# Trunk layer on eight cores: pool history in one padded load and store, gate rows and merge weights issued in another order, the sample job's state products in two separated pairs

**Profile.** The page is one execution under the profiler, slowest core; times in us unless marked ns, Lnnn a source line. Parts: engine busy times, 40 slices in busy tenths (PEclk is TensorE's granted clock), DMA queues, the critical chain, the costliest instruction groups (busy, mean ns, idle before and its releaser), DMA issues.

```text
span 1462.2 us, 27154 instructions; the slowest of 8 cores (1434.0 to 1462.2 us)
## 1 busy us (share of the span) xinstructions
PE 1235.3 (84%) x8920; PEld 656.2 (45%) x8920; DVE 727.9 (50%) x1509; ACT 553.0 (38%) x910; POOL 230.4 (16%) x188
## 2 busy tenths in 40 slices
PE   1467989998998989767795986999999999899993
PEld 0234545564655555423342443454444444344453
DVE  0467575686768677558352477532222221133445
ACT  4224344444535445223112654523323232523333
POOL 0014131332233133100452022100000000000000
PEclk9878778899999999979798998899999999999995
DMA  9942536272635536178888433422212112713212
GB/s 275 309 162 75 149 118 186 89 214 87 216 112 162 171 123 207 65 93 21 250 282 271 149 116 115 160 83 105 87 58 87 50 60 92 259 60 116 72 59 73
DMA packets 96358, 198.75 MB, mean 136 GB/s; under 512 B 21600, under 2 KB 46304, under 8 KB 85472
## 3 DMA queue, kind: packets, MB, share of 16 engines
q1 hardware_dynamic: 96224, 197.02, 44.9%
HBM read 151.92 MB, written 45.09 MB: 135 GB/s over the span
## 4 chain that ended last, share of the span: by engine, by line
PE 68%; DMA 11%; DVE 8%; issue 6%; ACT 5%; SPq 1%; DVEq 0%; ACTq 0%
PE PS L425 49%; PE PS L698 9%; PE PS L606 4%; DVE arena L916 3%; DMA arena<-wma 3%; DVE arena L917 2%; DMA arena<-wd 2%; DVE arena L973 2%; DMA arena<-wada 2%; DMA arena<-wo 1%; ACT arena L720 1%; DVE arena L922 1%; DMA arena<-xT 1%; PE PS L519 1%; DMA arena<-win 1%
## 5 line engine op out<-in xcount | busy, mean ns | idle before, releaser
L425 PE MATMUL PS<-arena 128*128 128x512 bf16 (+1 forms) x4320 | 889.0, 365 | 81.7 <-ACT arena L720 24.7
L425 PEld LDWEIGHTS PS<-arena 128*128 128x128 bf16 x4320 | 394.3, 101 | 512.8 <-issue 192.1
L916 DVE TENSOR_TENSOR arena<-arena,PS 128x512 bf16<-128x512 f32 (+3 forms) x230 | 174.5, 764 | 249.5 <-PE PS L425 221.2
L917 DVE SCALAR_TENSOR_TENSOR arena<-PS,arena 128x512 f32<-128x512 f32 (+2 forms) x146 | 98.6, 686 | 224.9 <-PE PS L698 103.1
L917 DVE SCALAR_TENSOR_TENSOR arena<-arena,PS 128x128 f32<-128x128 f32 (+1 forms) x336 | 135.1, 408 | 106.9 <-PE PS L468 40.7
L698 PE MATMUL PS<-arena 128*128 128x512 bf16 (+1 forms) x880 | 178.4, 364 | 1.3 <-DVE arena L916 0.7
L720 ACT ACTIVATE arena<-arena 128x2048 bf16<-128x2048 f32 (+3 forms) x68 | 103.8, 1530 | 127.9 <-DMA arena<-wma 58.9
L884 ACT ACTIVATE arena<-PS 128x512 f32<-128x512 f32 (+1 forms) x110 | 58.4, 532 | 210.4 <-PE PS L425 207.8
L698 PEld LDWEIGHTS PS<-arena 128*128 128x128 bf16 x880 | 81.6, 103 | 83.0 <-issue 10.3
L1321 POOL TENSOR_TENSOR arena<-arena 128x512 bf16<-128x512 bf16 (+1 forms) x40 | 42.7, 1066 | 395.1 <-DVE arena L917 276.8
L869 ACT ACTIVATE arena<-arena 128x512 bf16<-128x512 f32 (+1 forms) x80 | 44.8, 560 | 153.8 <-DVE arena L917 132.6
(11 more groups left out here) (71 smaller groups left out, 815.0 us busy)
## 6 DMA issues: line engine op xcount, KB each, us to landing
arena<-wada SPq DMA_DIRECT2D x24, 1024.0 KB, 8.3
arena<-wgu SPq DMA_DIRECT2D x22, 1024.0 KB, 5.0
arena<-win SPq DMA_DIRECT2D x18, 1024.0 KB, 7.2
arena<-gates SPq DMA_DIRECT2D x16, 1088.0 KB, 10.0
arena<-xT SPq DMA_DIRECT2D x8, 2048.0 KB, 15.1
gates<-arena SPq DMA_DIRECT2D x64, 256.0 KB, 5.9
arena<-wd SPq DMA_DIRECT2D x16, 704.0 KB, 4.6
arena<-wmb SPq DMA_DIRECT2D x16, 512.0 KB, 5.5
```

The lines of the kernel that those rows point to most:

```text
L425: i = e.matmul(out, lhsT=wv[:, k, col:col + 128], rhs=act[:, k, c0:c0 + n], start=k == 0, stop=k == kc - 1)
L916: TT = lambda out, in0, in1, op: e.tensor_tensor(out=out, in0=in0, in1=in1, op=op)
L917: STT = lambda out, in0, sc, in1, op0, op1: e.scalar_tensor_tensor(out=out, in0=in0, scalar=sc, in1=in1, op0=op0, op1=op1)
```

**Old kernel.**

- time, median of 3 runs: 1447.3 us (1445.98 to 1451.41)
- profiled execution: its time, and the span of its slowest core: 1463.78 us, 1462.2 us
- spans of the eight cores in it: 1434.0 to 1462.2 us
- granted TensorE clock, mean of a core: 0.911 to 0.935
- PE busy: 1235.3 us (84%)
- DVE busy: 727.9 us (50%)
- ACT busy: 553.0 us (38%)
- POOL busy: 230.4 us (16%)
- chain that ended last: PE 68%, DMA 11%, DVE 8%, issue 6%, ACT 5%

**Reference program.**

```python
def trunk_layer(x, c, pool_buf, hgrn_s, start, lb, ...):
    mod = jax.nn.silu(c) @ w_ada + b_ada
    sh1, sc1, g1, sh2, sc2, g2 = jnp.split(mod[:, None, :], 6, axis=-1)
    u = x * (1 + sc1) + sh1
    z = u @ w_in
    z_pool, z_q, z_f, z_i, z_og, z_ga, z_gb = jnp.split(z, ...)
    y_pool, new_buf = pool_mixer(z_pool, pool_buf, start, w_pool_grp, pool_scale)   # trailing-window means, 15 history rows
    y_hgrn, new_s = hgrn2_mixer(z_q, z_f, z_i, z_og, hgrn_s, lb, hgrn_norm_w)       # gated recurrence, 8 heads, chunks of 64
    merged = jax.nn.sigmoid(z_ga) * (y_pool @ w_a) + jax.nn.sigmoid(z_gb) * (y_hgrn @ w_b)
    x = layer_norm(ALPHA * x + g1 * (merged @ w_out), ln1_g, ln1_b)
    h = x * (1 + sc2) + sh2
    ffn = (jax.nn.silu(h @ w_gate) * (h @ w_up)) @ w_down
    x = layer_norm(ALPHA * x + g2 * ffn, ln2_g, ln2_b)
    return x, new_buf, new_s
```

**Modification.** Three things are changed together.

- The pool history comes in one load of a padded array ([128, 4, 16, 24], the host puts the 15 rows of history at 1..15 and zeros elsewhere) into four buffers that reuse the gate-spill buffers, and goes out in one store of the same shape; the host cuts it. Before, there were four loads and four stores of 15 of 24 elements, two buffers, and a memset.
- The weights of the first four merge units (mb0, mb1, ma0, ma1) are loaded ahead of the history and the gate rows and cast on GpSimd instead of ScalarE; ma2 and mb2 are loaded during the pool stage; gate row 0 has a buffer of its own and is loaded before the pool stage; from row 5 on, the weights of a unit go ahead of its rows; the `wo` weights go ahead of `gu`; the last ten merge products are five a and then five b instead of alternating; the first x tile for the output projection goes to the place of the pool results and is loaded after the last a product instead of after the last product.
- In the sample job the state products 0 and 1 stay where they were, and 2 and 3 come after the out-gate projection and a gate matmul of the same iteration.

```diff
@@ -86,6 +86,7 @@
         SPL = v3(carve(24, BF16), 3)
         wbf_off = apos[0]
         WBF = [carve(2048, BF16) for _ in range(NWB)]
+        tas_off = apos[0]
         TAS = [carve(512, F32) for _ in range(4)]
         STG = [None] * NSTG
         for i in reversed(range(2)):
...
@@ -142,7 +143,9 @@
         ZP = [carve(528, F32) for _ in range(3)]
         PA, PB = [carve(528, F32) for _ in range(2)]
         MT = [carve(512, BF16) for _ in range(4)]
-        ZPS = [v3(carve(16 * 24, F32), 16) for _ in range(2)]
+        ZPSA = carve_at(tas_off, 4 * 16 * 24, F32)
+        ZPS = [v3(ZPSA[:, g * 384:(g + 1) * 384], 16) for g in range(4)]
+        A0ROW = carve_at(mrg_off + 2 * 2 * NT, NT, F32)
         PAS, PBS = [v3(carve(16 * 24, F32), 16) for _ in range(2)]
         T16 = carve(16, F32)
         m_end = apos[0]
...
@@ -150,7 +153,7 @@
         GROW = [carve_at(ut_off + i * 4 * NT, NT, F32) for i in range(4)]
 
         x2_off = mrg_off + 34816
-        XR = [v3(carve_at(yhg_off, 4096, F32), 8), v3(carve_at(yhg_off + 16384, 4096, F32), 8), v3(carve_at(g_off, 4096, F32), 8)]
+        XR = [v3(carve_at(g_off, 4096, F32), 8), v3(carve_at(yhg_off, 4096, F32), 8), v3(carve_at(yhg_off + 16384, 4096, F32), 8)]
         RBQ = [carve_at(x2_off + 12288 + i * 1024, 512, BF16) for i in range(8)]
         TS1 = carve_at(x2_off + 12288 + 8192, 1024, F32)
 
...
@@ -332,14 +335,23 @@
 
 
         HQ = [("b", j, ti) for j in range(2) for ti in range(5)] + [("a", j, ti) for j in range(2) for ti in range(5)]
-        HQ += [(ab, j, ti) for j in range(2, 8) for ti in range(5) for ab in "ab"]
+        HQ += [(ab, j, ti) for j in range(2, 7) for ti in range(5) for ab in "ab"] + [(ab, 7, ti) for ab in "ab" for ti in range(5)]
         HX = {key: x for x, key in enumerate(HQ)}
         HBANK = [(0, 1, 2, 7)[x % 4] for x in range(10)] + [x % 8 for x in range(10, 80)]
         for x, (ab, j, ti) in enumerate(HQ):
             freed[UI[("m" + ab, j)]] = ("mg", x + 1)
         NTM = 8
-        tm_free = lambda x: x - 9 if x < 20 else 11 + (x - 20) // 2
+        MADD, tm_free = [], {}
+        for x in range(10, 80):
+            ab, j, ti = HQ[x]
+            if j < 2 or ab == "b":
+                MADD.append(x)
+                tm_free[x] = len(MADD)
+                if j >= 2:
+                    tm_free[HX[("a", j, ti)]] = len(MADD)
         ROWS = [("a", 0), ("a", 1)] + [(ab, j) for j in range(2, 8) for ab in "ab"]
+        GBUF = [A0ROW] + [GROW[(r - 1) % 4] for r in range(1, 14)]
+        GSEM = [("gl4", 16)] + [("gl%d" % ((r - 1) % 4), 16 * ((r - 1) // 4 + 1)) for r in range(1, 14)]
         zb = [("z", q) for q in range(8)] + [("h", 0), ("z", 8), ("z", 9), ("z", 10), ("h", 1), ("z", 11), ("z", 12), ("h", 2), ("z", 13)]
         zb += [("z", 14), ("z", 15), ("h", 3), ("z", 16), ("h", 4), ("z", 17), ("h", 5), ("z", 18), ("z", 19)] + [("h", x) for x in range(6, 10)]
         ZB, ypos = [], {zb.index(("z", min(19, y + 4 + y // 10))): y for y in range(13)}
...
@@ -455,21 +467,24 @@
                     m = e.matmul(PS[3][:, t_], lhsT=KT[i % 2][:, t_], rhs=Q2[i % 2][:, t_], start=True, stop=True)
                 m.then_inc(s["att"], 1)
 
-            def states(i):
+            def states(i, part):
                 h, t = HJ[i]
-                e.wait_ge(s["kc"], i + 1)
-                e.wait_ge(s["vt"], i + 1)
-                if i:
-                    e.wait_ge(s["st"], ST0[i])
-                    if h:
-                        e.wait_ge(s["sa"], 4 * h)
+                if part == 0:
+                    e.wait_ge(s["kc"], i + 1)
+                    e.wait_ge(s["vt"], i + 1)
+                    if i:
+                        e.wait_ge(s["st"], ST0[i])
+                        if h:
+                            e.wait_ge(s["sa"], 4 * h)
                 if t < 4:
+                    if part:
+                        return
                     for c in range(8):
                         e.matmul(PS[5 + c % 2][:, (c // 2) * 128:(c // 2 + 1) * 128], lhsT=KTT[(c % 2) * 64:(c % 2 + 1) * 64, c // 2, :],
                                  rhs=VT[i % 3][(c % 2) * 64:(c % 2 + 1) * 64, c // 2, :], start=True, stop=True).then_inc(s["kv"], 1)
                 else:
                     e.wait_ge(s["vx"], h + 1)
-                    for g in range(4):
+                    for g in (2 * part, 2 * part + 1):
                         if g >= 2:
                             e.wait_ge(s["sa"], 4 * h + g - 1)
                         e.matmul(PS[5 + g % 2][:, :], lhsT=KTT[g * 32:(g + 1) * 32, 0, :], rhs=VX[g * 32:(g + 1) * 32, :, :],
...
@@ -590,13 +605,15 @@
                 if i + 1 < NJ:
                     decay_in(i + 1)
                 if 0 <= it - 1 < NJ:
-                    states(it - 1)
+                    states(it - 1, 0)
                 if i < NJ:
                     bk = rbank("g", i)
                     unit_ready(UI[("v", h)])
                     mm8(bk[:, :n], vo, 128, UT, c0, n, s["pg"])
                 if gfill(it, 1) is not None:
                     gate_in(gfill(it, 1))
+                if 0 <= it - 1 < NJ:
+                    states(it - 1, 1)
                 if 0 <= it - 2 < NJ:
                     outs(it - 2)
                 if i < NJ:
...
@@ -817,9 +834,7 @@
                             e.wait_ge(s["po"], 5 * h)
                         e.activation(out=S0B, in_=S0, func=AF.Copy).then_inc(s["s0b"], 1)
 
-            done[0] = mb0
-            e.wait_ge(s["cast"], mb0)
-            cast_to(mb0)
+            done[0] = UI[("ma", 2)]
 
             def pool_evict(q):
                 g, ti = q // 5, q % 5
...
@@ -838,8 +853,8 @@
                     e.activation(out=ZP[zi % 3][:, 16:16 + n], in_=PS[5 + q % 2][:, :n], func=AF.Copy).then_inc(s["za"], 1)
                 else:
                     e.wait_ge(s["z"], q + 1)
-                    e.wait_ge(s["zsl%d" % (g % 2)], 16 * (g // 2 + 1))
-                    e.activation(out=ZPS[g % 2][:, :, 16:24], in_=s3(PS[5 + q % 2][:, 0:128]), func=AF.Copy).then_inc(s["za"], 1)
+                    e.wait_ge(s["zsl"], 16)
+                    e.activation(out=ZPS[g][:, :, 16:24], in_=s3(PS[5 + q % 2][:, 0:128]), func=AF.Copy).then_inc(s["za"], 1)
 
             def pool_scale(y):
                 g, (c0, n) = y // 5, TILES[y % 5]
...
@@ -850,8 +865,9 @@
             for k, (kind, x) in enumerate(ZB):
                 if kind == "z":
                     pool_evict(x)
-                    if x in (2, 4, 6):
-                        cast_to(mb0 + x // 2)
+                    if x == 19:
+                        e.wait_ge(s["cast"], UI[("ma", 2)])
+                        cast_to(UI[("mb", 2)])
                 elif kind == "y":
                     pool_scale(x)
             cast_to(UI[("wo", 3)])
...
@@ -1130,16 +1146,13 @@
             e.wait_ge(s["np"], 8)
             e.wait_ge(s["nps"], 16 * 8)
             e.wait_ge(s["s0s"], 16 * 8)
-            for i in range(2):
-                e.memset(ZPS[i], 0.0).then_inc(s["zs"], 1)
-
             def pool_windows(y):
                 g, ti = y // 5, y % 5
                 n = TILES[ti][1]
                 wdw = 2 << g
                 e.wait_ge(s["za"], y + 1)
                 M = MT[y % 4]
-                cur = ZPS[g % 2] if ti == 4 else ZP[(4 * g + ti) % 3]
+                cur = ZPS[g] if ti == 4 else ZP[(4 * g + ti) % 3]
                 Z = cur
                 for j in range(g + 1):
                     sh = 1 << j
...
@@ -1176,10 +1189,10 @@
                     gate, out = TB[j][:, c0:c0 + n], TB[j][:, c0:c0 + n]
                 else:
                     r = ROWS.index((ab, j))
-                    e.wait_ge(s["gl%d" % (r % 4)], 16 * (r // 4 + 1))
-                    gate, out = GROW[r % 4][:, c0:c0 + n], TM[x % NTM][:, :n]
+                    e.wait_ge(s[GSEM[r][0]], GSEM[r][1])
+                    gate, out = GBUF[r][:, c0:c0 + n], TM[x % NTM][:, :n]
                     if x >= 10 + NTM:
-                        e.wait_ge(s["mrg"], tm_free(x - NTM))
+                        e.wait_ge(s["mrg"], tm_free[x - NTM])
                 e.wait_ge(s["mg"], x + 1)
                 STT(out, gate, 1.0, PS[HBANK[x]][:, :n], ALU.add, ALU.mult).then_inc(s["tm"], 1)
 
...
@@ -1335,16 +1348,23 @@
                         sem, v = freed[BEFORE[w]]
                         e.wait_ge(s[sem], v)
                         e.tensor_copy(out=wslot(w)[:, :nel], in_=STG[stg_slot[w]][:, :nel]).then_inc(s["cast"], 1)
+            for w in range(mb0, UI[("ma", 2)]):
+                nel = units[w][1]
+                e.wait_ge(s["stg%d" % stg_slot[w]], 16 * stg_cnt[w])
+                e.wait_ge(s["cast"], w)
+                sem, v = freed[BEFORE[w]]
+                e.wait_ge(s[sem], v)
+                e.tensor_copy(out=wslot(w)[:, :nel], in_=STG[stg_slot[w]][:, :nel]).then_inc(s["cast"], 1)
             e.wait_ge(s["s0s"], 16 * 8)
-            for x in range(10, 80):
+            for x in MADD:
                 ab, j, ti = HQ[x]
```

(60 more changed lines are left out.)

**Predicted.** The prediction took TensorE's waits as the place of the gain, with a TensorE-bound feed-forward behind that only shifts. Head 28, pool 10, merge 11 and output projection 10 sum to 59 us off 1447: 1388 us, range 1366 to 1416.

**Outcome.** Change in run time: -5.0%.

| | before | after |
|---|---|---|
| time, median | 1449.4 us (1445.98 lowest) | 1376.9 us (1374.73 lowest) |
| ratio | | 0.9502, 95% interval 0.9468 to 0.9537 |
| profiled execution: its time | 1463.78 us | 1374.73 us |
| PE busy | 1235.3 us (84%) | 1189.1 us (87%) |
| granted clock, mean of a core | 0.911 to 0.935 | 0.951 to 0.956 |

Both medians include one execution of a slower state, in which the cores of one die show a lower clock (1550.10 us before, 1512.78 us after); without them they are 1447.3 and 1375.9 us, 71.4 us apart, and all ratios are taken without such executions. So the stages are compared further down on cores that lack it.

A forecast was written before the change was run, and what follows sets the result against it.

The forecast's parts named there:

- Head stage: In the sample jobs, splitting the state products removes TensorE's bank wait and the slow matmuls after it: 28 us for 8 heads.
- 3.5 us per head: In the sample jobs, the saving counted per head out of up to 5.1 us, giving 28 us for 8 heads.
- some will return as other waits: In the sample jobs, part of the up to 5.1 us per head comes back as other waits, so 3.5 us is counted.
- Pool stage: Early wma load and GpSimd cast remove TensorE's 10.52 us wait for ScalarE; VectorE's window sums then bound the stage: 10 us.
- small history packets: In the pool stage, the wma load takes 13.78 us behind gate rows and these packets, holding ScalarE's cast and TensorE 10.52 us.
- Merge products: In the merge stage, the 9.02 us TensorE wait for the wma load and other short stalls go: 11 us.
- The gate rows kept pace: In the merge stage, gate rows have to keep pace with products that start sooner, which makes DMA nearly the limit.
- x for the output projection: At the output projection, x asked for one row of products earlier lands 10 us sooner relative to the products.
- the 21 us from the last merge product to x: Before the output projection, products end at 782.3 us and x lands at 803.0, about 21 us later.
- Everything behind only shifted: Behind the changed stages, a TensorE-bound feed-forward and its own weights only shift, so savings should reach the end.

**Why the prediction was right, and which of its terms were mis-sized.**

The forecast was 1388 us, a sum of 59 us saved in four places; the kernel took 1376.9 us, 72 us less, inside the range of 1366 to 1416. The main cause is twofold, and each half was run by itself: the separated state products bring about 35 us (with them alone the clean cores took 1403.2 instead of 1437.7 us, ratio of times 0.9732), and the new order of loads and casts behind the head stage brings about 32 us (with everything but the split 1405.2 us, ratio 0.9767). "Clean" are cores without a stretch at clock 0.81; stages are compared on them.

- **Head stage, forecast 28 us, measured 36.8.** The mechanism held: TensorE idled 2.42 us for a PSUM bank in a sample job, and then ran sixteen matmuls at a lowered clock, in 6.35 us instead of 3.63. The mis-sized term is the 3.5 us per head that I let stand of a possible 5.1 (2.4 of waiting and 2.7 of clock), as "some will return as other waits". From one sample job to the next a clean core took 62.5 us before and 57.7 with the split, 4.9 us less, so hardly anything returned. The two parts of the 5.1 were mis-sized too, in opposite ways. The clock was worth less: with the wait kept but filled with ten useless matmuls the clock no longer fell, and only 11.3 us of the 36 came back, 1.6 per head and not 2.7. The 6.35 us were a long dip; on two clean cores of before the sixteen took 5.2 us in the mean. The waits were worth more: the fourth state product waited as well, and together the four took 3.1 us per head longer than two unhindered pairs. The filler took about as long as the wait, 2.33 us, so it saved none of it.
- **Pool stage, forecast 10 us, measured 11.0.** One cause was as said: ScalarE, in order, sat in a cast whose wma load came behind two gate rows. TensorE stood for it 9.0 us in the mean of the eight cores of before. With those weights loaded before the rows and cast on GpSimd, what TensorE waits for there is VectorE's window sums (2.89 and 4.07 us). The forecast left out a second wait, 3.7 us in the mean: with two buffers for the history SyncE waited for each small store to land (11.33 us on one core), and ScalarE for a transfer that stood behind it. With four buffers that wait is gone. The forecast blamed "small history packets"; the form of the pieces is not the cause in the new order: with eight small transfers and four buffers the clean cores took 1369.3 us against 1370.0. How much the four buffers bring was not run apart.
- **Merge products, forecast 11 us, measured 12.8.** The 9.02 us wait for the wma weights that stood behind four gate rows is gone, and 400 matmuls run in one block of 76.6 us. The gate rows kept pace; DMA did not become the limit there.
- **x for the output projection, forecast 10 us, measured 7.5.** The direction was right. Put back late in the otherwise same kernel, the load costs 10.6 us, close to what was forecast. But the forecast took the 21 us from the last merge product to x as a time that only x sets, and this is the step that was too coarse. On the two clean cores of before TensorE stood 9.9 us of them for x, in the kernel after 1.6 us in the mean of eight cores, and not at all on one. The 12.5 us that are left there are a wait of 5.2 us for ScalarE's cast of the `wo` weights and two products that take 5.7 us, in part at the lower clock, where an earlier x changes nothing. Nor was the load a whole row of products early: SyncE, in order, stood behind a `wo` load that waited for a staging buffer, and issued x 2.5 us before the products ended on the profiled core.
- **Everything behind only shifted**, as forecast: 655.2 us before and 655.6 after.

The four stages give 67.7 us, the medians 72.5, or 71.4 by the executions that the ratio uses. The stretch at 0.81 is not the reason: in an execution of before in which no core had it (1447.9 us) the eight cores took 1440.8 us in the mean, and those of after 1370.0, 70.8 us less. So the difference is for the most part that the stages of before are those of two cores that took 1437.7 us, 3 us less than this mean. Which of the single reorderings (early weights, GpSimd cast, row 0 in its own buffer, four history buffers) carries how much of the 24 us of the pool and merge stages was read from the traces and not run apart.

**What to carry to other kernels.**

When two products wait for a bank that another engine must read first, put other matmuls between the pairs: it saves the wait (25 us here) and also the lowered clock behind it (11 us), and a fill of useless matmuls shows how much is which. A price read from one row can be a long one: take the mean over the cores and repetitions. In an in-order engine a cast is only as early as the slowest load ahead of its weights in the queue, so order the queue by who needs the data first. Small pieces cost nothing measurable here once no engine waited for them; with an in-order queue that waited for each store to land, TensorE stood 3.7 us in the mean. After a change that ends a stage sooner, look again at the load that the next stage opens with: it must be asked for sooner as well, and it is not asked for sooner if it stands in an in-order list behind a load that waits for a buffer.

**What the runs showed that I had not expected.**

- A granted clock of 0.81 for 100 to 150 us on two to six cores in five of the eight profiles, with the old head stage and with the new, beginning at about 130 us and lasting to about 230 or 280; 4.36 us for sixteen matmuls against 3.63, and 21 us on a core's span. The slowest core sets the time, so it can hide or feign an effect of a few per cent; comparing cores without it brought head stages of the same form within 2 us of each other in different runs.
- The costs of idleness in the head stage: 11.3 us of clock beside 20.0 us of waits for VectorE (the waits of before, core 5):

```profile
PE PS L475 <- DVE arena L917: 20.0, 14, 2.8
```
